# A two-layer transformer step on one core: another order of expert units, one down product for the shared expert, and results copied with a step

**Profile.** How to read it: one execution, slowest core, us unless ns; L and a number is a source line. 1 busy time by engine, 2 the same in 40 slices (tenths; PEclk the granted TensorE clock), 3 DMA queues, 4 the chain that set the end, 5 groups by cost and what they waited for, 6 DMA issues and landing times.

```text
span 1622.4 us, 19678 instructions
## 1 busy us (share of the span) xinstructions
PE 1330.9 (82%) x7687; PEld 839.6 (52%) x7687; DVE 347.8 (21%) x760; ACT 274.6 (17%) x523; POOL 38.0 (2%) x71
## 2 busy tenths in 40 slices
PE   5899888888879877977869978897887987787775
PEld 3685658644436434533447757853543643344333
DVE  1114212421111211211130162342111111121113
ACT  1124210210010111101111352121010110111012
POOL 3000000200000000000000000000000000000000
PEclk8899779798999999999879986988999998999987
DMA  9748787599797999999993400549989699999992
GB/s 347 242 150 301 283 346 291 184 392 400 290 410 288 349 397 403 386 409 409 400 318 106 149 11 4 182 163 397 373 314 409 262 378 407 394 392 409 406 396 94
DMA packets 152335, 496.56 MB, mean 306 GB/s; under 512 B 16030, under 2 KB 36618, under 8 KB 151856
## 3 DMA queue, kind: packets, MB, share of 16 engines
q1 hardware_dynamic: 149712, 490.39, 78.7%
q0 software_dynamic: 2528, 4.88, 0.9%
HBM read 493.46 MB, written 1.74 MB: 305 GB/s over the span
## 4 chain that ended last, share of the span: by engine, by line
PE 62%; DMA 23%; SPq 6%; DVE 4%; ACT 3%; issue 2%; POOL 0%; DVEq 0%; POOLq 0%
DMA ring<-in_moe_w_up 21%; PE ps L1181 15%; PE ps L1214 7%; PE ps L1082 7%; SPq L500 5%; PE ps L754 5%; PE ps L1071 4%; PE ps L999 4%; PE ps L939 3%; PE ps L761 3%; PE ps L1163 2%; PE ps L651 2%; PE ps L706 2%; PE ps L1154 2%; DMA ring<-in_w_ada 1%
## 5 line engine op out<-in xcount | busy, mean ns | idle before, releaser
L1181 PE MATMUL ps<-ring,hslots 128*32 128x512 f32 (+2 forms) x2048 | 375.1, 715 | 174.9 <-DMA ring<-in_moe_w_up 174.8
L1181 PEld LDWEIGHTS ps<-ring,hslots 128*32 128x32 f32 (+2 forms) x2048 | 111.3, 138 | 429.9 <-issue 429.5
L1214 PE MATMUL ps<-ring,hidT 128*32 128x512 f32 (+1 forms) x1024 | 163.6, 610 | 8.4 <-DMA ring<-in_moe_w_down 7.0
L1859 DVE TENSOR_TENSOR hid<-ps,silu_g 128x256 f32<-128x256 f32 x48 | 29.9, 624 | 565.4 <-ACT silu_g L1465 565.4
L1082 PE MATMUL ps<-slotT,y_hi 128*128 128x256 f32 x352 | 140.9, 400 | 0.0
L1082 PE MATMUL ps<-slotT,y_lo 128*128 128x256 f32 x352 | 139.2, 396 | 0.0
L1082 PEld LDWEIGHTS ps<-slotT,y_hi 128*128 128x128 f32 x352 | 115.3, 328 | 4.6 <-issue 4.6
L1082 PEld LDWEIGHTS ps<-slotT,y_lo 128*128 128x128 f32 x352 | 116.1, 330 | 0.5
L1465 ACT ACTIVATE silu_g<-ps 128x256 f32<-128x256 f32 x48 | 18.5, 385 | 576.2 <-PE ps L1181 551.1
L1071 PE MATMUL ps<-sel,h_hi 128*128 128x256 f32 x352 | 99.5, 314 | 1.8 <-DVE sel L1796 1.6
L1214 PEld LDWEIGHTS ps<-ring,hidT 128*32 128x32 f32 (+1 forms) x1024 | 47.3, 122 | 92.1 <-issue 84.9
(11 more groups left out here) (324 smaller groups left out, 1197.1 us busy)
## 6 DMA issues: line engine op xcount, KB each, us to landing
ring<-in_moe_w_gate SPq DMA_DIRECT2D x256, 512.0 KB, 8.2
ring<-in_moe_w_up SPq DMA_DIRECT2D x256, 512.0 KB, 9.8
ring<-in_moe_w_down SPq DMA_DIRECT2D x256, 512.0 KB, 8.5
ring<-in_w_ada SPq DMA_DIRECT2D x96, 512.0 KB, 10.6
ring<-in_w_in SPq DMA_DIRECT2D x36, 512.0 KB, 7.8
ring<-in_w_out SPq DMA_DIRECT2D x16, 512.0 KB, 8.3
shw<-in_sh_w_gate SPq DMA_DIRECT2D x2, 1024.0 KB, 7.2
shw<-in_sh_w_up SPq DMA_DIRECT2D x2, 1024.0 KB, 9.3
```

What stands on the lines that cost most here:

```text
L1181: m = mm(ps[s * e:s * e + s, 5, :], hslots[:, buf, 4 * h + b, at + s * e:at + s * e + s], w[:, :, b, :], start=(h == 0 and b == 0), stop=( ...
L1214: m = mm(ps[s * e:s * e + s, 6 + c, :], hidT[:, f, s * e:s * e + s], w[:, f, c * 512:(c + 1) * 512], start=(f == 0), stop=(f == 1))
```

**Starting point.**

| what | us |
|---|---|
| median of three runs | 1622.39 |
| lowest and highest of them | 1622.31, 1622.77 |
| the profiled execution | 1624.23 |
| its span in the trace | 1622.4 |
| expert stages of layer 0, first up product to last scatter | 306.9 to about 833 |
| expert stages of layer 1 | 1071.9 to about 1598 |

**Reference program.**

```python
def moe_ffn(h, w_router, b_router, w_gate, w_up, w_down, ws_gate, ws_up, ws_down):
    scores = sigmoid(h @ w_router)
    idx = top_k(scores + b_router, 6)
    gate = ROUTE_SCALE * scores[idx] / sum(scores[idx])      # 0 elsewhere
    hid = silu(h @ w_gate[e]) * (h @ w_up[e]) * gate[..., e] # for each of 64 experts
    routed = sum over e of hid[e] @ w_down[e]
    shared = (silu(h @ ws_gate) * (h @ ws_up)) @ ws_down
    return routed + shared
```

**Change tried.** The order of the stages is another one: `FFSGSMMSGSMMSMSMMSBSDSSBS`. It has the same units (2 F, 7 M, 11 S, 2 B) and the same two G stages, and a new stage D. In G the down product is gone: the hidden values of the group are copied into `over_hT`, one half of its columns for each group, and D makes the down product for both groups at once, 16 matmuls of 256 columns instead of 2 x 16 of 128. The wait for the transposed copy, which stood in G ahead of its down product, now stands at the head of each stage. The copies into `y_hi` and `y_lo` put a block's 128 columns next to each other: they write (and for `y_lo` also read `y_hi`) with a step of 256 elements, and the scatter's weight loads are contiguous.

```diff
-    for kind in "FFSSGMSMSGBSMSMSBSMSMSMS":
-        if kind == "G":
-            stages.append(("shared", stages.count(("shared", 0))))
+    for kind in "FFSGSMMSGSMMSMSMMSBSDSSBS":
+        if kind in "GD":
+            stages.append(("shared", stages.count(("shared", 0))) if kind == "G" else ("down", 0))
...
-NU, NST = len(WORK), len(STAGES)
+NU = len(WORK)
+NST = NU + NG
...
-        y_block = lambda y, b: y[:, (b // BL) * HROWS:(b // BL + 1) * HROWS].rearrange("s (p c) -> s c p", c=BL)[:, b % BL]
+        y_half = lambda y, h: y[:].rearrange("s (b h p) -> s h p b", b=BL, h=BH)[:, h]
+        y_block = lambda y, b: y[:, ((b % BL) * BH + b // BL) * P:((b % BL) * BH + b // BL + 1) * P]
+        down_half = lambda h: B(6 + h).rearrange("s (p b) -> s p b", b=BL)
...
                     turn_hidden(t)
-                    wait(pe, "hidT_copied", l, t + 1)
+
+                def shared_down():
+
                     w = shw[:, 2].rearrange("p (f n) -> p f n", f=2)
                     for b in range(KB):
                         for f in range(2):
-                            mm(ps[:, b // 2, (b % 2) * TT + g * T:(b % 2) * TT + (g + 1) * T], block(w[:, f], b), hidT[:, f, :],
+                            mm(ps[:, b // 2, (b % 2) * TT:(b % 2 + 1) * TT], block(w[:, f], b), over_hT[:, f, :],
                                start=False, stop=False, skip_group_check=True)
...
-                for t, (kind, k) in enumerate(STAGES):
+                t, scattered = 0, True
+                for kind, k in STAGES:
+                    wait(pe, "hidT_copied", l, t)
...
-                    else:
+                    elif kind == "shared":
                         shared(t, k, done)
                         scattered = True
+                    else:
+                        shared_down()
+                        continue
+                    t += 1
...
                     wait(act, "turned", l, t + 1)
+                    if kind == "shared":
+                        fn(over_hT[:, :, u * T:(u + 1) * T], ps[:, 5, 0:256].rearrange("p (f t) -> p f t", f=2), ACT.Copy)\
+                            .then_inc(S["hidT_copied"][0], 1)
+                        continue
                     fn(hidT[:].rearrange("p f t -> p (f t)"), ps[:, 5, 0:256], ACT.Copy).then_inc(S["hidT_copied"][0], 1)
-                    if kind == "shared":
-                        continue
...
-                        fn(y_hi[:, c * HROWS:(c + 1) * HROWS], B(6 + c), ACT.Copy, scale=gslot[:, 0:1])\
+                        fn(y_half(y_hi, c), down_half(c), ACT.Copy, scale=gslot[:, 0:1])\
                             .then_inc(S["yhi_done"][0], 1)
...
-                        h = slice(c * HROWS, (c + 1) * HROWS)
-                        v.scalar_tensor_tensor(y_lo[:, h], B(6 + c), gslot[:, 0:1], y_hi[:, h].bitcast(F32),
+                        v.scalar_tensor_tensor(y_half(y_lo, c), down_half(c), gslot[:, 0:1], y_half(y_hi, c).bitcast(F32),
                                                ALU.mult, ALU.subtract).then_inc(S["y_ready"][0], 1)
```

More of the change, by code:

```diff
@@ L1219, in unit @@
                             m.then_inc(S["y_half"][0], 1)
-                scattered = True
-                for t, (kind, k) in enumerate(STAGES):
+                t, scattered = 0, True
+                for kind, k in STAGES:
+                    wait(pe, "hidT_copied", l, t)
                     if kind == "unit":
@@ L1457, in visit @@
                     fn(over_hT[:].rearrange("p f t -> p (f t)"), B(6), ACT.Copy).then_inc(V[l]["over_copied"], 1)
-                for t, (kind, u) in enumerate(STAGES):
+                for t, (kind, u) in enumerate(x for x in STAGES if x[0] != "down"):
                     if kind == "unit":
```

**Effect.** The edit saved 3.1% of the run time.

The changed kernel takes 1571.51 us (median of four runs, 1567.68 to 1573.09) beside 1622.35 for the kernel before: a ratio of 0.9691, interval 0.9671 to 0.9711. All ten runs of the changed kernel have their median near 1568.7. The forecast was 1563.8, a gain of 58.6 us; the gain was 50.8 us in this measurement and 54.0 in the second.

What follows compares the result with a forecast made beforehand. The weights' DMA transfer bounds the expert stages, idle when TensorE frees ring slots late. 61.3 us idle removed, less 2.0 at G and 0.7 at layer ends, gains 58.6: 1565.6, median 1563.8 us; range 1555 to 1583.

Steps and rivals of the forecast that it cites:

- Scatter: Each unit's scatter matmuls, with weight loads made contiguous, would take 1.87 us instead of 3.74, in each of 22 units.
- Shared expert: G would shrink to 9.6 us and D take 7.6, saving 7.9 us of TensorE a layer.
- Copies: Stepped `y_hi` and `y_lo` copies would take 1.20 and 1.17 us, hidden except at layer ends: +0.7 for two layers.
- Order: Reordered units issue the same work; loads in hand would nearly last, leaving 0.5 us idle at each of four G.
- S, G, S: covered by 0.6: At a G between S units, loads in hand last until 30.7 us; new ones flow at 30.1.
- the ledger: Running count of how long DMA loads in hand last against when ring slots come free; held right within 1.5 us.
- The 14.0 for the S unit: From an S unit's second up half landing: up 6.0, gather 1.14, scatter 1.87, 1.38, down 3.57 make 14.0 us.
- a restart of 3.0: Extra 3.0 us a DMA restart costs after its queue ran dry, from 11.0 us idle in windows against 8.0 reckoned.
- The sum: 61.3 us idle DMA removed, less 2.0 at G stages and 0.7 at layer ends: 58.6 us gained, giving 1565.6.
- the last step: From profiled execution to median: the median was put 1.84 us below, turning 1565.6 into 1563.8 us.
- A transfer that slows when never idle: Rival for expert loads: at 395 GB/s throughout, loads take 2.65 instead of 2.56 us, +35, about 1599 us; chance 0.06.
- The clock did fall: Rival: TensorE waits more, its clock falls and it becomes the bound, slower than before at 1750 us; chance 0.04.

Runs made afterwards that it cites:

- the first experiment: The changed kernel once more with no edit, in more rounds, against the kernel before: 1567.46 us, ratio 0.9669.

**Why the prediction was right, and where it was off.**

**The bound and the mechanism** were right: idle transfer at the G and B stages was what could be gained, and TensorE's further saving turned into waiting. The half scatter and the moved units show it, not only the trace.

**Scatter**: 1.91 measured, 1.87 predicted; weight loads 190 and 191 ns where the gather's row gave 196. The rule of the Trainium skill, "TensorE: Matmul & The Clock Gate" (section "LDWEIGHTS (loading the stationary operand)"), which gives a weight load's time by its columns and has no term for a step, does not hold here: the same 128 columns took 328 ns with a step and 191 without. Another page of the Trainium skill would fit, though no run here separates its reason from another: "SBUF — State Buffer", section "Specifications (TRN2)", says that SBUF has lines of 16 bytes and wants two accesses to each for full bandwidth; a step of four float32 is one access to a line.

**Shared expert**: G 9.74 (9.6 predicted), D 7.84 (7.6) and mostly hidden, which the run with D at the end shows.

**Copies**: 1162 and 1110 ns (1200 and 1170 predicted), hidden in the stages, which the run with plain copies and the four waits for `y_lo` show. At the layer's end:

```profile
1534.03 3.64 PE L1219 MATMUL ps<-ring,hidT 128*32 128x512 f32 x32 [1.33 <-DMA ring<-in_moe_w_down]
...
1538.97 1.10 DVE L1902 SCALAR_TENSOR_TENSOR y_lo<-ps,gslot,y_hi 128x512 fp32r<-128x512 f32 x1 [0.59 <-ACT y_hi L1492]
1540.19 1.13 DVE L1910 SCALAR_TENSOR_TENSOR xT<-ps,mod,xT 128x128 f32<-128x128 f32 x4
```

From the start of the down product to the first sum 6.16 us, against 5.80 in the earlier trace rows: +0.36 where +0.35 was predicted. (In layer 0 it is 7.54 against 5.79, because the down product, after a wait of 2.86 us, took 5.09 instead of 3.64.)

**Order, the term that was mis-sized.** The step "S, G, S: covered by 0.6", with 0.5 us idle left at each G, measured 1.6 to 2.8, and 1.2 to 2.2 in the first experiment's trace, inside the stated 0 to 3. Two things were off.

First, the ledger reads low. Of the stretches in the earlier trace rows it gave 16.0 and 0.7 where the windows say 17.5 and 2.2: 1.5 too little both times. The prediction took this for an error to either side, and its cover of 0.6 was less than that error. From the S unit's second up half to the next free slots it reckoned 27.1 us. At the second G of both layers the first experiment's trace shows just that, 27.13 and 27.17, so by the ledger nothing is lost there. These are layer 0's two up halves (441.77 to 465.26 + 3.64), and then the windows of both layers:

```profile
441.77 4.99 PE L1186 MATMUL ps<-ring,hslots 128*32 128x512 f32 x32 [5.25 <-DMA ring<-in_moe_w_up]
...
465.26 3.64 PE L1186 MATMUL ps<-ring,hslots 128*32 128x512 f32 x32 [0.47 <-ACT over_hT L1478]
...
466.00:490.00 24.00, 15.49 (x118) 6.00 (x112) 5.60 (x10) 3.68 (x5) 0.00 (x0) 0.93 1.01 387
...
1200.00:1225.00 25.00, 17.29 (x133) 7.54 (x131) 5.06 (x10) 3.69 (x7) 0.00 (x0) 0.93 1.01 390
```

1.3 and 1.2 us are idle all the same. With 1.5 added to it, the ledger would have said 0.9 at each G. The experiments lean the same way: wherever the ledger called a stretch dry, the windows gave 0.6 to 3.3 us more than it did. What the 1.5 us are made of stays open.

Second, at other G stages the way to the next free slots was longer. In front of a layer's first G now stands the layer's third unit, and that unit has a step that the prediction left out: a product at L1203 and then, ahead of its transposes, a wait for a list from VectorE:

```profile
355.45 0.38 PE L1203 MATMUL ps<-over_diag,cst 128*128 128x128 f32 x2
...
356.19 0.44 PE L654 MATMUL ps<-cst,hid 128*128 128x128 f32 x2 [0.36 <-DVE over_list L1879]
```

From the end of its second up half to its down product it takes 5.4 us, where the prediction's terms (1.14, 1.87 and 1.38) make 4.39. In the kernel before, another S unit stood between this one and G. With this 1.0 us and an up half of 6.3 to 6.5 us, three of the four first G stages in the two traces took 28.6 to 28.8 instead of 27.1, and lost 2.0 to 2.3; the fourth, whose up half took 4.97, took 27.3 and lost 1.7.

The second G of layer 0 in the trace of the result took longest, 30.6 us (441.21 to 468.19 + 3.64), and lost most. The 14.0 for the S unit supposed that its four down loads are there when TensorE comes to them. They weren't: the down product waited 2.64 us and began 12.0 us after the up half, where four loads at 2.56 take 10.2. SyncE's queue shows when those loads were issued (start, length, what it issues):

```profile
437.61 4.18 SPq L503 DMA_DIRECT2D ring<-in_moe_w_down  x8
```

TensorE's row of the unit's first up half, which freed their slots:

```profile
431.02 6.58 PE L1186 MATMUL ps<-ring,hslots 128*32 128x512 f32 x32 [3.79 <-DMA ring<-in_moe_w_up]
```

And the windows of that time, with the columns as above:

```profile
438.00:442.00 4.00, 0.79 (x4) 0.23 (x8) 0.00 (x0) 0.00 (x0) 0.00 (x0) 0.80 1.01 342
442.00:446.00 4.00, 4.00 (x32) 1.04 (x24) 0.00 (x0) 0.00 (x0) 0.00 (x0) 0.77 1.00 358
446.00:450.00 4.00, 4.00 (x37) 3.96 (x34) 1.32 (x2) 0.74 (x2) 0.00 (x0) 1.00 0.99 366
```

The half came after a wait and took 6.58 us instead of 3.64, so the down loads were issued only 3.6 us before the second up half's own were there, that is with 1.4 loads in hand. By the ledger that is enough for a restart of 3.0. But the transfer fell to 342 to 366 GB/s for 12 us with its engines busy all the time, and lost 1.6 us by the rates. In the first experiment's trace the same loads were issued at 436.52, 5.3 us before the second up half at 441.77, and the transfer stayed at 409 GB/s from 434 to 466. So a thin store of loads in hand seems to cost something that the ledger, which counts a loss only once the store is empty, leaves out. This is read from one stage in two traces; no run changed the store by itself. It is not new either: in the kernel before, the down loads of the earlier trace rows's S unit were issued at 374.51, 4.2 us ahead of its second up half, and the transfer read 370 GB/s from 378 to 382.

**The sum.** The profiled execution of after took 1567.68, 2.1 above the sum's 1565.6: 8.4 us at the G stages instead of 2.0 is 6.4 too much, and some 4 us came back elsewhere. From the first up product to the residual's first sum a layer took 524.9 us before, and the prediction's terms make it 495.6. It took 500.8 and 493.4 here, and 497.3 and 497.3 in the first experiment's trace. With the idle time measured at the G stages put in, the terms give both layers of that trace and layer 0 of this one within about 1 us. So what came back lies in layer 1 of this one execution, where no term of the prediction stands for it: that it made up for most of the G stages is luck. The rest of the distance lies in the last step: that the median of before lies 1.84 below its profiled execution was carried over to after, whose profiled execution is below its median (1571.51 in the same runs). With runs some 5 us to either side, the step had no basis.

**The rivals.** A transfer that slows when never idle did not come: full slices still read 409. The clock did fall, to a mean of 0.85 to 0.90 in the windows shown. The up halves at 431.02 and 441.21, after waits of 3.79 and 3.61 us, took 6.58 and 4.91 us, with a granted clock of 0.63 from 434 to 438 and 0.77 from 442 to 446; the one at 473.57, after a wait of 1.74, took 3.64 like an undisturbed one. The Trainium skill, "TensorE: Matmul & The Clock Gate" (section "HAM oscillation — how this bites in real kernels"), says that bursts which each wait long for a transfer start on the low clock, and the first two of these rows agree; but the transfer set the time, and the slower starts mostly lay beside it; the one at 431.02, which freed slots late, did not wholly. "No window below 395 but the first 40 us" was wrong: the G windows read 361 to 383, and the 20 us behind D in layer 0 read 380.

**What to carry to other kernels.**

Where a prefetch ring feeds the engine, write down at each stage how long the loads in hand last and when the next slots come free: work that frees nothing costs there and is free elsewhere, so moving it or cutting it at that one place gains more than making all stages shorter (here 15.8 us taken off TensorE at the right place gained about 31, 82 us spread over all units gained 14.5). Do it again for the changed kernel: look which unit now stands ahead of the stage and what steps of its own it has. And when such a ledger is held against known stretches, look at the sign of its misses. Two misses of the same size in the same direction are a term to add, not an error to either side. Where a layout makes one engine's reads slow, pay for the step in a copy on an engine that has time.

**What was not expected of the hardware.**

VectorE's copy into `y_lo` writes with a step of 256 elements and also reads `y_hi` with that step. It takes 1110 ns, +361, no more than the stepped write alone was estimated to add (+420); the bound with the read priced too was 1590. And ScalarE's write with a step of 1024 bytes takes 1162 ns, close to the 1110 of the copy with a step of 16 bytes in the earlier trace rows, so the length of the step made little difference.
